# Scans for the gates' prefix sums, an earlier change of stage, an earlier turn of the gates, and three value units moved, in an eight-core transformer layer

## The chip, the cores and the metric

The program runs on the 8 cores of one Trainium2 chip. Each core has TensorE (PE; its weight loads are shown apart as PEld), VectorE (DVE), ScalarE (ACT), GpSimd (POOL) and SyncE (SP), which run their own instruction streams and wait for each other on semaphores. The metric is the device time in microseconds of the slowest core.

## The reference

One layer of a diffusion trunk: a feed-forward half step (FFN1), a token mixer (differential attention beside a bidirectional mLSTM), and a second feed-forward half step (FFN2). Each part is preceded by an RMS norm whose scale and shift come from a conditioning vector (adaLN, 9 vectors from `c @ w_ada`).

```python
def layer(x, mods, l, p, ctx):
    m = [mods[:, j][:, None, :] for j in range(N_MOD)]
    hh = rmsnorm(x, g[0]) * (1 + m[1]) + m[0]
    x = x + 0.5 * m[2] * swiglu(hh, p['ffn1_w1'][l], p['ffn1_w3'][l], p['ffn1_w2'][l])
    hh = rmsnorm(x, g[1]) * (1 + m[4]) + m[3]
    y, ctx_out = token_mixer(hh, p, l, ctx)
    x = x + m[5] * y
    hh = rmsnorm(x, g[2]) * (1 + m[7]) + m[6]
    x = x + 0.5 * m[8] * swiglu(hh, p['ffn2_w1'][l], p['ffn2_w3'][l], p['ffn2_w2'][l])
    return x, ctx_out
```

The mLSTM has 4 heads of 256 columns and chunks of tokens. Per chunk its input and forget gates give a running sum `b = cumsum(log f)`, running maxima `m_t` of the stabilised gates, and from these the decay matrix; the sums run forward for one direction and backward for the other. The attention has 8 heads of 64+64 query/key columns and 128 value columns.

## The kernel before

Every core holds its activations in SBUF as columns of tokens: three groups of 512 (group 0: 512 own prompt tokens; group 1: 256 own sample tokens and 256 of others; group 2: 512 of others).

FFN1 goes in two halves of 11 blocks of 128 hidden columns (`pe_ffn1`, `pe_gate_products`, L929). Between the blocks TensorE computes rows of the adaLN product for later (`pe_ada_rows`, L956, blocks `a4` to `a17` of `w_ada`) and turns them (L968). After each half comes the second product (L1010), in order of output blocks `oc` for half 0 and of token groups for half 1. All of these weights come over one queue that POOL issues in program order, by the table `F1LOADS`: `g` is a pair of gate weights, `a` a block of `w_ada` (1 MB), `w` the four quarters of `w2` for one half. A `g` waits until its ring slot has been used, an `a` from `a6` on until TensorE has used the block two before it.

At the end of FFN1 the second norm is made, per group: ACT squares of x (L1485), TensorE sums over partitions (`pe_norm`, L888 and L889), ACT root (L1496, L1498), DVE scale by the root (L1797) and by the conditioning (L1807), which then counts up the semaphore `hh` (4, 5, 6 for groups 0, 1, 2).

The mixer follows one list, `mixer_order()`, which every engine walks. `F` tokens ("fills", `pe_fill`, L1112, L1117, L1128) are units of the input projection: 8 matmuls of 512 or 256 columns (or 16 of 256) into a PSUM bank, `ps[n % 2]` for fill n, emptied by ACT or DVE; fill n waits until fill n-2 is emptied. `o` is the output gate (16 units, sigmoid on ACT), `q`, `k`, `v`, `x` belong to an mLSTM head, `aq`, `ak`, `av` to the attention. `GPX` and `GPO` are the gate products for the other and the own tokens; ACT makes their logarithms, DVE the running sums and maxima (`dve_gates_others`, `dve_gates_own`). `GTX` and `GTO` turn the results into columns (L1163), after ACT has made exponentials of them (L1623 to L1634). `D`, `S`, `KT`, `PF`, `ST`, `AV` are the mLSTM head's own work, `HN` and `TR` its norm and turn. In the attention `MS`, `KC`, `PM` are norms and rotation of queries and keys, `SC` scores (L1340, exponentials on ACT, L1724 to L1732), `AO` the product with the values (L1366), `SA`, `HA`, `TA` the norm and turn of the output. The loop over attention heads weaves into head h the projection of head h+1 (`attn_stream`, `paced`), among it three value units of a pair of heads where `attn_fills` has them. ACT loads a table of functions (ACT_TABLE_LOAD) when it goes between sigmoid, exponential and so on.

The running sums are made by doubling steps, each one instruction over all columns:

```python
    while sft < 768:
        ch.wait()
        ch.inc(V.tensor_tensor(X[dst], X[src], T.FX[src][:, 512 - sft:1280 - sft], ALU.add))
        src, dst, sft = dst, 3 - dst, 2 * sft
```

## Time and profile before

| | us |
|---|---|
| median of 3 runs (lowest, highest) | 1171.85 (1171.83, 1172.49) |
| the profiled execution, its own time | 1175.4 |
| span of its slowest core (core 1) | 1173.6 |
| span of its fastest core (core 6) | 1164.9 |
| PE busy, core 1 | 1057.5 (90%) |
| DVE, ACT, POOL busy, core 1 | 460.9, 386.7, 89.1 |
| DMA: 104.43 MB moved | mean 89 GB/s |

TensorE is busy nine tenths of the span, and it works through one program in order, so a change counts by how it shortens TensorE's waits (or its work). The sections of the span on core 1: adaLN and start to 102 us, FFN1 from there to 437, the mixer's projection and gates to 522, the four mLSTM heads to 676, the attention to 888, merge and output projection to 997, FFN2 to the end.

### The profile page before, as it was taken

What the parts mean: (1) busy time and instruction counts of PE and PEld (TensorE: products, weight loads), DVE (VectorE), ACT (ScalarE), POOL (GpSimd) and SP (SyncE); (2) the same over time, 40 slices, a digit from 0 to 9 for tenths busy, and PEclk for the clock granted to TensorE, in tenths of its full rate; (3) what the DMA queues carried; (4) which work ended last, traced back from release to release, by engine and by line L of the source; (5) the groups of instructions that cost most, each with busy time, mean ns of one, the idle gap of its engine ahead of it and who ended that gap; (6) DMA issues with size and microseconds to landing.
All of it is one profiled execution on the core that took longest, in us unless ns stands there. A gap on an engine that the chain in (4) does not pass through costs nothing.

```text
span 1173.6 us, 19664 instructions; the slowest of 8 cores (1164.9 to 1173.6 us)
## 1 busy us (share of the span) xinstructions
PE 1057.5 (90%) x6830; PEld 589.6 (50%) x6830; DVE 460.9 (39%) x991; ACT 386.7 (33%) x832; POOL 89.1 (8%) x167
## 2 busy tenths in 40 slices
...
DMA packets 31313, 104.43 MB, mean 89 GB/s; under 512 B 7988, under 2 KB 17332, under 8 KB 22900
## 3 DMA queue, kind: packets, MB, share of 16 engines
...
## 4 chain that ended last, share of the span: by engine, by line
PE 77%; DMA 8%; ACT 6%; DVE 4%; issue 4%; POOL 1%; another core or an unknown queue 0%; DVEq 0%; ACTq 0%; POOLq 0%
PE ps L929 13%; PE ps L1010 10%; PE ps L1049 9%; PE ps L1128 9%; PE ps L1430 7%; PE ps L1069 5%; DMA arena<-w_ada 4%; PE ps L1117 4%; DMA wring<-f1w 4%; PE ps L909 4%; PE ps L1112 4%; PE ps L1366 3%; ACT arena L1732 2%; PE ps L1340 2%; PE ps L1444 2%
## 5 line engine op out<-in xcount | busy, mean ns | idle before, releaser
L929 PE MATMUL ps<-hh,wring 128*128 128x512 bf16 x864 | 192.6, 383 | 0.0
L1861 DVE TENSOR_TENSOR arena<-arena,ps 128x512 bf16<-128x512 f32 (+1 forms) x110 | 69.5, 634 | 276.3 <-PE ps L929 173.9
L1522 ACT ACTIVATE arena<-ps 128x512 f32<-128x512 f32 (+1 forms) x110 | 60.9, 555 | 307.5 <-PE ps L929 197.6
L1128 PE MATMUL ps<-hh,wring 128*128 128x512 bf16 (+1 forms) x704 | 136.9, 343 | 5.3 <-ACT arena L1560 2.3
L929 PEld LDWEIGHTS ps<-hh,wring 128*128 128x128 bf16 x864 | 84.3, 99 | 106.6 <-issue 10.5
L1049 PE MATMUL ps<-hh,wring 128*128 128x512 bf16 (+1 forms) x704 | 114.9, 326 | 0.9 <-DVE arena L1861 0.9
L1010 PE MATMUL ps<-arena 128*128 128x512 bf16 x528 | 114.8, 379 | 0.0
L1128 PEld LDWEIGHTS ps<-hh,wring 128*128 128x128 bf16 x704 | 65.9, 98 | 62.2 <-issue 13.7
L1049 PEld LDWEIGHTS ps<-hh,wring 128*128 128x128 bf16 x704 | 68.8, 98 | 46.5 <-issue 1.4
L1010 PEld LDWEIGHTS ps<-arena 128*128 128x128 bf16 x528 | 51.6, 98 | 62.0 <-issue 0.4
L1117 PE MATMUL ps<-wring,hh 128*128 128x256 bf16 x576 | 69.9, 276 | 0.1
L1869 DVE SCALAR_TENSOR_TENSOR x<-ps,modG,x 128x512 f32<-128x512 f32 (+1 forms) x48 | 29.6, 618 | 98.1 <-PE ps L1010 50.7
L1117 PEld LDWEIGHTS ps<-wring,hh 128*128 128x128 bf16 x576 | 55.3, 99 | 9.6 <-issue 1.4
L1069 PE MATMUL ps<-arena 128*128 128x256 bf16 (+1 forms) x352 | 57.4, 326 | 0.0
L909 PE MATMUL ps<-hh,wring 128*128 128x512 bf16 x192 | 45.3, 399 | 11.7 <-DMA wring<-f1w 11.7
L1732 ACT ACTIVATE arena<-ps,arena 128x256 bf16<-128x256 f32 x128 | 50.0, 475 | 13.8 <-PE ps L1340 13.8
L1340 PE MATMUL ps<-arena 64*128 64x256 bf16 x256 | 39.0, 289 | 11.1 <-ACT arena L1727 4.0
L1112 PE MATMUL ps<-wring,hh 128*128 128x512 bf16 x192 | 46.3, 386 | 0.0
L1069 PEld LDWEIGHTS ps<-arena 128*128 128x128 bf16 x352 | 34.4, 98 | 22.8
L1485 ACT ACTIVATE nm_sqb<-x 128x1024 bf16<-128x1024 f32 (+1 forms) x24 | 19.5, 835 | 76.0 <-DVE x L1869 20.2
L1366 PE MATMUL ps<-arena 128*128 128x129 bf16 x512 | 38.6, 239 | 1.3 <-DVE arena L2229 0.7
L1366 PEld LDWEIGHTS ps<-arena 128*128 128x128 bf16 x512 | 34.5, 108 | 7.2 <-issue 7.2
...
## 6 DMA issues: line engine op xcount, KB each, us to landing
...
```

The lines of the kernel that those rows point to most:

```text
L909: inst = E.matmul(T.ps[2 * (i % 3) + w][:, 0:512], wj[:, kc, :], T.hh[:, g, kc, :], start=(kc == 0), stop=(kc == KC - 1))
L929: inst = E.matmul(ps[:, 0:n], wv[:, kc, j * 128:(j + 1) * 128], T.hh[:, g, kc, 0:n], start=(kc == 0), stop=(kc == KC - 1))
L1010: inst = E.matmul(T.ps[out % 6][:, 0:512], wv[:, fc, (oc % 2) * 128:(oc % 2 + 1) * 128], g3[:, fc, g * 512:(g + 1) * 512], start=(fc == 0) ...
L1049: inst = E.matmul(T.ps[2 * (idx % 3) + w][:, 0:n], wv[:, kc, j * 128:(j + 1) * 128], T.hh[:, g, kc, 0:n], start=(kc == 0), stop=(kc == KC ...
L1069: inst = E.matmul(T.ps[n % 6][:, 0:w], wv[:, fc, (oc % 2) * 128:(oc % 2 + 1) * 128], g3[:, fc, g * 512:g * 512 + w], start=(fc == 0), stop ...
L1112: inst = E.matmul(ps[:], hv(T, kc, 768 + u[2] * 128, 128), wv[:, kc, :], start=(kc == 0), stop=(kc == KC - 1))
L1117: inst = E.matmul(ps[:, i * 256:(i + 1) * 256], hv(T, kc, (2 * u[2] + i) * 128, 128), wv[:, kc, c0:c0 + 256], start=(kc == 0), stop=(kc == ...
L1128: inst = E.matmul(ps[:, 0:w], wv[:, kc, c0:c0 + 128], hv(T, kc, t0, w), start=(kc == 0), stop=(kc == KC - 1))
L1366: inst = E.matmul(T.ps[3 + c][:, qt * 256:qt * 256 + 129], ex[:, c, kt, qt * 128:(qt + 1) * 128], v, start=(kt == 0), stop=(kt == nkt - 1))
L1430: inst = E.matmul(ps[:, 0:n], wv[:, kc, c0:c0 + 128], hv(T, kc, t0, n) if act is None else act[:, kc, t0:t0 + n], start=(kc == 0), stop=(k ...
L1732: inst = A.activation(out=T.Es[:, c, kt], in_=ps[:, j * 256:(j + 1) * 256], func=AF.Exp, scale=T.kcol[h % 2][:, 2 * kt + c:2 * kt + c + 1])
L1861: V.tensor_tensor(dst, T.sil[idx % 2][:, 0:n], T.ps[2 * (idx % 3) + 1][:, 0:n], ALU.mult).then_inc(S.mul, 1)
```

## The change

1. **Loads of FFN1.** `w` is split: `w0` and `w1` load quarters 0 and 1 of `w2`, new entries `v0` and `v1` quarters 2 and 3, `v0` later than `w0`. `a6` goes ahead of `g2`, `a9` ahead of `g3`, `a14` ahead of `g5`.
2. **Change of stage.** At the end of FFN1 the sums of groups 0 and 1 are made after `oc` 2 instead of `oc` 5, ACT squares pairs of `oc` as they come, and DVE scales in halves between the residuals of `oc` 3 to 6 instead of in one piece after `oc` 7. Group 2's sums stand behind the first fill instead of ahead of it. The `o` units go by group: four of 512 columns and then four of 256, twice. The first four have a bank each (`ps` 0, 1, 3, 4), and only the first and the fifth wait for `hh`.
3. **Scans.** Each doubling loop of the gates is one `tensor_tensor_scan` (for the backward maxima over a reversed view).
4. **Turn of the gates.** `GTX` and `GTO` come straight behind head 0's `v` units; the 8 `q` and `k` units of head 1 that stood ahead of them go into the stream of mLSTM head 0, which now has 17 units instead of 9.
5. **Value units.** `av` 0 to 2 of pair 1 leave the stream that is woven into attention head 0, and stand among `MS`, `KC` and `PM` of head 0 at the end of the mLSTM. POOL's copies and SP's stores of two of them move with them.

```diff
-            [("F", "av", (h + 1) // 2, i) for i in ((0, 1, 2) if h % 2 else (3, 4, 5)) if 0 < h < 7])
+            [("F", "av", (h + 1) // 2, i) for i in ((0, 1, 2) if h % 2 else (3, 4, 5)) if 1 < h < 7])
...
-    o = [("F", "o", c, g) for c in range(8) for g in range(2)]
-    out = o[:8] + [("GPX",), ("GPO",)] + o[8:] + F(of_head(0, "qkv")) + F(of_head(1, "qk")) + [("GTX",), ("GTO",)]
+    o = [("F", "o", c, g) for b in range(2) for g in range(2) for c in range(4 * b, 4 * b + 4)]
+    out = o[:8] + [("GPX",), ("GPO",)] + o[8:] + F(of_head(0, "qkv")) + F(of_head(1, "qk"))[:0] + [("GTX",), ("GTO",)]
...
-    rest = [F(of_head(1, "vx")), F(of_head(2, "qkvx")), F(of_head(3, "qkvx")), first]
+    rest = [F(of_head(1, "qkvx"))[0:], F(of_head(2, "qkvx")), F(of_head(3, "qkvx")), first]
...
-    out += [("HN", 3), v[0], v[1], ("TR", 3, 0), ("TR", 3, 1), ("MS", 0, "q0"), ("MS", 0, "k0"), v[2], ("MS", 0, "q1"), ("KC", 0),
-            ("PM", 0, "q1"), ("PM", 0, "k1"), ("PM", 0, "k2")]
+    w = [("F", "av", 1, i) for i in range(3)]
+    out += [("HN", 3), v[0], v[1], ("TR", 3, 0), ("TR", 3, 1), ("MS", 0, "q0"), v[2], ("MS", 0, "k0"), w[0], ("MS", 0, "q1"), ("KC", 0),
+            ("PM", 0, "q1"), w[1], ("PM", 0, "k1"), ("PM", 0, "k2"), w[2]]
...
-F1LOADS = ("g0", "a4", "g1", "a5", "w0", "g2", "a6", "a7", "a8", "g3", "a9", "a10", "a11", "g4", "w1", "a12", "a13",
-           "g5", "a14", "a15", "a16", "a17")
+F1LOADS = ("g0", "a4", "g1", "a5", "w0", "a6", "g2", "a7", "v0", "a8", "a9", "g3", "a10", "a11", "g4", "w1", "v1", "a12", "a13",
+           "a14", "g5", "a15", "a16", "a17")
...
-            pool_w2_load(k, n)
+            pool_w2_load(k, n, (0, 1) if what[0] == "w" else (2, 3))
...
-            if hf == 1 and g > 0 and oc == 5:
+            if hf == 1 and g > 0 and oc == 2:
                 pe_norm(k, 3 + g - 1, 512)
-    pe_norm(k, 5, 512)
...
-    ps = T.ps[n % 2]
-    if n >= 2:
-        e, c = FILL_AT[FILLS[n - 2]]
+    ps = fill_bank(T, n)
+    if n >= 4:
+        e, c = FILL_AT[FILLS[n - 4 if n < 6 else n - 2]]
         E.wait_ge(S.pa if e == "A" else S.pv, c)
     else:
 
-        E.wait_ge(S.res, 48)
-        E.wait_ge(S.hh, 4 + n)
+        E.wait_ge(S.res, (43, 44, 46, 47)[n])
+    if n in (0, 4):
+        E.wait_ge(S.hh, 4 + n // 4)
...
+def fill_bank(T, n):
+
+    return T.ps[(0, 1, 3, 4)[n] if n < 4 else n % 2]
...
-    for i in range(4):
+    for i in parts:
+        if x1 is not None:
+            A.wait_ge(S.res, x1 + 2 * (i + 1))
...
+            if t[1:] == FILLS[1]:
+                pe_norm(k, 5, 512)
             pe_fill(k, t[1:])
...
-            if hf == 1 and g > 0 and oc == 7:
-                dve_norm_scale(k, 3 + g - 1, g - 1, False)
-                dve_norm_mod(k, 3 + g - 1, g - 1, 512, 1)
+            if hf == 1 and g > 0 and oc in (3, 4):
+                dve_norm_scale(k, 3 + g - 1, g - 1, False, (oc - 3,))
+            if hf == 1 and g > 0 and oc in (5, 6):
+                dve_norm_mod(k, 3 + g - 1, g - 1, 512, 1, (oc - 5,))
...
-    while sft < 768:
-        ch.wait()
-        ch.inc(V.tensor_tensor(X[dst], X[src], T.FX[src][:, 512 - sft:1280 - sft], ALU.add))
-        src, dst, sft = dst, 3 - dst, 2 * sft
-    P = T.FX[src]
+    ch.wait()
+    ch.inc(V.tensor_tensor_scan(X[1], T.onesf[0:64, 0:1].to_broadcast([64, 768]), X[0], 0.0, ALU.mult, ALU.add))
+    P = T.FX[1]
```

Three places show how instructions move. The first is POOL's queue from the first loads of FFN1 on (L699 and L700 are blocks of `w_ada`, L692 and L693 pairs of gate weights, L708 and L709 quarters of `w2`). Before:

```order
L687 DMA wring<-f1w 128x1024 x8
L699 DMA arena<-w_ada 128x4096
L692 DMA wring<-f1w 128x4096 x2
L699 DMA arena<-w_ada 128x4096
L708 DMA arena<-f1w 128x2816 x4
L692 DMA wring<-f1w 128x3072 x2
L699 DMA arena<-w_ada 128x4096 x3
L692 DMA wring<-f1w 128x4096 x2
```

And in the changed kernel, from the same place on:

```order
L688 DMA wring<-f1w 128x1024 x8
L700 DMA arena<-w_ada 128x4096
L693 DMA wring<-f1w 128x4096 x2
L700 DMA arena<-w_ada 128x4096
L709 DMA arena<-f1w 128x2816 x2
L700 DMA arena<-w_ada 128x4096
L693 DMA wring<-f1w 128x3072 x2
L700 DMA arena<-w_ada 128x4096
L709 DMA arena<-f1w 128x2816 x2
L700 DMA arena<-w_ada 128x4096 x2
L693 DMA wring<-f1w 128x4096 x2
```

Two quarters of `w2` have moved behind two blocks of `w_ada` and a pair of gate weights, and `a6` and `a9` stand ahead of the gate weights that they stood behind.

The second place is TensorE's change from FFN1 to the mixer (L1010, L1011: second product of FFN1; L888 to L890: sums of the norm of group 2; L1128, L1129: fills of `o`). Before:

```order
L1010 MATMUL ps4<-arena 128x512 x11
L1010 MATMUL ps5<-arena 128x512 x11
L888 MATMUL pst1<-nm_sqb0,onesb 128x512
L889 MATMUL pst1<-nm_sqb0,onesb 128x512
L888 MATMUL pst1<-nm_sqb1,onesb 128x512
L889 MATMUL pst1<-nm_sqb1,onesb 128x512
L888 MATMUL pst1<-nm_sqb2,onesb 128x512
L889 MATMUL pst1<-nm_sqb2,onesb 128x512
L888 MATMUL pst1<-nm_sqb3,onesb 128x512
L889 MATMUL pst1<-nm_sqb3,onesb 128x512
L1128 MATMUL ps0<-hh,wring0 128x512 x8
L1128 MATMUL ps1<-hh,wring0 128x256 x8
```

And in the changed kernel, from the same second product on:

```order
L1011 MATMUL ps5<-arena 128x512 x11
L1129 MATMUL ps0<-hh,wring0 128x512 x8
L889 MATMUL pst1<-nm_sqb0,onesb 128x512
L890 MATMUL pst1<-nm_sqb0,onesb 128x512
L889 MATMUL pst1<-nm_sqb1,onesb 128x512
L890 MATMUL pst1<-nm_sqb1,onesb 128x512
L889 MATMUL pst1<-nm_sqb2,onesb 128x512
L890 MATMUL pst1<-nm_sqb2,onesb 128x512
L889 MATMUL pst1<-nm_sqb3,onesb 128x512
L890 MATMUL pst1<-nm_sqb3,onesb 128x512
L1129 MATMUL ps1<-hh,wring0 128x512 x8
L1129 MATMUL ps3<-hh,wring0 128x512 x8
```

One fill of 512 columns has moved ahead of the sums of group 2, and the fills behind them are of 512 columns too, each into its own bank.

The third place is TensorE at the end of the mLSTM, from the first norm of attention head 0 on (L1294, L1303: `MS`; L1309, L1318: `KC`; L1302, L1311: `PM`; L1117, L1118: value units; L1128, L1129: query and key units of head 1). Before:

```order
L1294 MATMUL pst0<-nm_sqb0,a_blk 128x512
L1294 MATMUL pst1<-nm_sqb0,a_blk 128x512
L1117 MATMUL ps0<-wring0,hh 128x256 x16
L1294 MATMUL pst0<-nm_sqb2,a_blk 128x256
L1309 MATMUL pst1<-a_blk,nm_sqb1 128x2 x8
L1302 MATMUL pst0<-nm_sqb2,a_perm 128x256
L1302 MATMUL pst1<-nm_sqb3,a_perm 128x512
L1302 MATMUL pst0<-nm_sqb3,a_perm 128x512
L1128 MATMUL ps1<-hh,wring1 128x512 x8
L1128 MATMUL ps0<-hh,wring1 128x512 x8
```

And in the changed kernel:

```order
L1303 MATMUL pst0<-nm_sqb0,a_blk 128x512
L1118 MATMUL ps0<-wring0,hh 128x256 x16
L1303 MATMUL pst1<-nm_sqb0,a_blk 128x512
L1118 MATMUL ps1<-wring0,hh 128x256 x16
L1303 MATMUL pst0<-nm_sqb2,a_blk 128x256
L1318 MATMUL pst1<-a_blk,nm_sqb1 128x2 x8
L1311 MATMUL pst0<-nm_sqb2,a_perm 128x256
L1118 MATMUL ps0<-wring0,hh 128x256 x16
L1311 MATMUL pst1<-nm_sqb3,a_perm 128x512
L1311 MATMUL pst0<-nm_sqb3,a_perm 128x512
L1118 MATMUL ps1<-wring0,hh 128x256 x16
L1129 MATMUL ps0<-hh,wring1 128x512 x8
```

The one value unit has become four, between the norms and the rotations, and the query and key units of head 1 come behind them.

## Rows read from the trace of the kernel before

**Rows 1.** Span and mean granted TensorE clock of two cores.

```profile
core 1: 1173.6 us, clock 0.975
core 6: 1164.9 us, clock 0.966
```

**Rows 2.** PE's waits, core 1, 95 to 200 us: total, times, longest.

```profile
PE pst L956 <- DMA arena<-w_ada: 7.4, 2, 5.7
```

**Rows 3.** The same for core 6.

```profile
PE pst L956 <- DMA arena<-w_ada: 0.8, 1, 0.8
```

**Rows 4.** PE in order of time, core 1: start, duration, what, idle before.

```profile
113.93 10.53 PE L929 MATMUL ps<-hh,wring 128*128 128x512 bf16 x48
...
130.93 1.02 PE L956 MATMUL pst<-arena,silu_c 128*2 128x512 bf16 x8 [5.68 <-DMA arena<-w_ada]
131.89 12.60 PE L929 MATMUL ps<-hh,wring 128*128 128x512 bf16 x48
```

**Rows 5.** POOL's issues in order of time: start, duration, what, idle before.

```profile
102.22 1.06 POOL L692 DMA_DIRECT2D wring<-f1w  x2 [89.56 <-PE ps L909]
103.26 0.54 POOL L699 DMA_DIRECT2D arena<-w_ada  x1
```

**Rows 6.** A stretch of 5 us; the last two columns are DMA share and GB/s.

```profile
120.00:125.00 5.00, 5.00 (x28) 2.73 (x27) 1.11 (x2) 0.63 (x2) 0.00 (x0) 1.00 1.01 172
```

**Rows 7.** PE in order of time, end of FFN1 to the gates' turn.

```profile
432.21 4.91 PE L1010 MATMUL ps<-arena 128*128 128x512 bf16 x22
439.32 0.38 PE L888 MATMUL pst<-nm_sqb,onesb 128*128 128x512 bf16 x1 [2.21 <-ACT nm_sqb L1485]
...
442.55 0.63 PE L889 MATMUL pst<-nm_sqb,onesb 128*128 128x512 bf16 x1
...
455.61 1.92 PE L1142 MATMUL ps<-hh,arena 128*64 128x512 bf16 x16
...
465.18 19.76 PE L1128 MATMUL ps<-hh,wring 128*128 128x512 bf16 x112 [1.45 <-ACT arena L1560]
484.99 5.40 PE L1117 MATMUL ps<-wring,hh 128*128 128x256 bf16 x48
...
501.52 0.65 PE L1163 MATMUL pst<-idf,arena 64*128 64x64 f32 x7
504.81 0.98 PE L1163 MATMUL pst<-idf,arena 64*128 64x64 f32 x7 [2.64 <-ACT arena L1634]
```

**Rows 8.** DVE in order of time: norm of group 2, doubling steps, last result.

```profile
449.60 2.67 DVE L1807 TENSOR_SCALAR hh<-hh,modA,modB 128x512 bf16<-128x512 bf16 x8
...
463.21 10.45 DVE L1931 TENSOR_TENSOR arena<-arena 64x768 f32<-64x768 f32 x10
...
494.88 0.15 DVE L1993 SCALAR_TENSOR_TENSOR arena<-arena 64x1 f32<-64x1 f32 x1
```

**Rows 9.** ACT in order of time, ahead of the gates' turn.

```profile
490.49 0.59 ACT L1566 CAST arena<-ps 128x512 bf16<-128x512 f32 x1 [1.16 <-PE ps L1117]
...
496.32 1.28 ACT L1623 ACT_TABLE_LOAD   x1
...
498.46 0.39 ACT L1624 ACTIVATE arena<-arena 64x128 f32<-64x128 f32 x1
```

**Rows 10.** PE in order of time, attention head 0.

```profile
689.02 0.86 PE L1340 MATMUL ps<-arena 64*128 64x256 bf16 x4 [0.83 <-ACT arena L1724]
690.35 1.03 PE L1128 MATMUL ps<-hh,wring 128*128 128x256 bf16 x8 [0.47 <-DVE arena L2031]
...
709.47 4.51 PE L1366 MATMUL ps<-arena 128*128 128x129 bf16 x48
```

**Rows 11.** PE in order of time, attention heads 5 and 6.

```profile
839.68 2.89 PE L1366 MATMUL ps<-arena 128*128 128x129 bf16 x48
...
846.39 0.40 PE L1340 MATMUL ps<-arena 64*128 64x256 bf16 x4
...
866.00 4.77 PE L1366 MATMUL ps<-arena 128*128 128x129 bf16 x48
```

More of the change, by code:

```diff
@@ L699, in pool_ada_load, with pool_w2_load @@
     G.dma_start(out=T.aw[b % 2][:].rearrange("p k n -> p (k n)"), in_=k.I["w_ada"][b]).then_inc(S.aw[b % 2], 16)
-def pool_w2_load(k, hf):
+def pool_w2_load(k, hf, quarters):
     G, T, S, I = k.nc.gpsimd, k.T, k.S, k.I
-    for q in range(4):
+    for q in quarters:
         if hf:
@@ L1129, in pe_fill @@
     inst.then_inc(S.pj, 1)
+def fill_bank(T, n):
+    return T.ps[(0, 1, 3, 4)[n] if n < 4 else n % 2]
 def pe_gates_others(k):
     T, S, E = k.T, k.S, k.nc.tensor
+    E.wait_ge(S.res, 48)
     E.wait_ge(S.hh, 6)
@@ L1469, in pe_program, with act_norm_squares @@
     pe_ffn2(k)
-def act_norm_squares(k, j, g, own, res=None):
+def act_norm_squares(k, j, g, own, res=None, parts=range(4), x1=None):
     T, S, A = k.T, k.S, k.nc.scalar
-    for i in range(4):
+    for i in parts:
+        if x1 is not None:
+            A.wait_ge(S.res, x1 + 2 * (i + 1))
         sqv = T.sqb[i][:].rearrange("p (c n) -> p c n", c=2)
@@ L1549, in act_fill @@
     n = FILLS.index(u)
-    ps = T.ps[n % 2]
+    ps = fill_bank(T, n)
     A.wait_ge(S.pj, n + 1)
@@ L1778, in act_program @@
     for g in range(3):
-        A.wait_ge(S.res, 24 + 8 * (g + 1))
-        act_norm_squares(k, 3 + g, g, False)
+        act_norm_squares(k, 3 + g, g, False, x1=24 + 8 * g)
         act_norm_root(k, 3 + g, 512)
@@ L1786, in act_program, with dve_norm_scale, dve_norm_mod @@
     act_ffn2(k)
-def dve_norm_scale(k, j, g, own):
+def dve_norm_scale(k, j, g, own, halves=(0, 1)):
     T, S, V = k.T, k.S, k.nc.vector
     V.wait_ge(S.nrt, j + 1)
+    a, b = 4 * halves[0], 4 * halves[-1] + 4
     for x, o, n in xpieces(T, g, own):
-        inst = V.tensor_tensor(T.hh[:, g, :, o:o + n], x[:], T.rstd[j % 2][:, o:o + n].unsqueeze(1).to_broadcast([128, KC, n]), ALU.mult)
-    inst.then_inc(S.nrx, 1)
-def dve_norm_mod(k, j, g, n, ni):
+        inst = V.tensor_tensor(T.hh[:, g, a:b, o:o + n], x[:, a:b, :], T.rstd[j % 2][:, o:o + n].unsqueeze(1).to_broadcast([128, b - a, n]), ALU.mult)
+    if halves[-1] == 1:
+        inst.then_inc(S.nrx, 1)
+def dve_norm_mod(k, j, g, n, ni, halves=(0, 1)):
     T, S, V = k.T, k.S, k.nc.vector
@@ L1805, in dve_norm_mod @@
     w = WHICH[g]
-    for kc in range(KC):
+    for kc in range(4 * halves[0], 4 * halves[-1] + 4):
         inst = V.tensor_scalar(T.hh[:, g, kc, 0:n], T.hh[:, g, kc, 0:n], T.modA[:, ni, kc, w:w + 1], T.modB[:, ni, kc, w:w + 1],
                                ALU.mult, ALU.add)
-    inst.then_inc(S.hh, 1)
+    if halves[-1] == 1:
+        inst.then_inc(S.hh, 1)
 def dve_norm_half(k, i):
@@ L1927, in dve_gates_others @@
     ch.inc(V.tensor_tensor(X[0], X[0], mu, ALU.mult))
-    src, sft, dst = 0, 1, 1
-    while sft < 768:
-        ch.wait()
-        ch.inc(V.tensor_tensor(X[dst], X[src], T.FX[src][:, 512 - sft:1280 - sft], ALU.add))
-        src, dst, sft = dst, 3 - dst, 2 * sft
-    P = T.FX[src]
+    ch.wait()
+    ch.inc(V.tensor_tensor_scan(X[1], T.onesf[0:64, 0:1].to_broadcast([64, 768]), X[0], 0.0, ALU.mult, ALU.add))
+    P = T.FX[1]
     ch.wait()
@@ L1964, in dve_gates_own @@
     V.wait_ge(S.g_lo, 1)
-    src, sft, dst = 0, 1, 1
-    while sft < 256:
-        ch.inc(V.tensor_tensor(T.FO[dst][:, 128:384], T.FO[src][:, 128:384], T.FO[src][:, 128 - sft:384 - sft], ALU.add))
-        ch.wait()
-        src, dst, sft = dst, 3 - dst, 2 * sft
-    P = T.FO[src]
+    ch.inc(V.tensor_tensor_scan(T.FO[1][:, 128:384], T.onesf[0:64, 0:1].to_broadcast([64, 256]), T.FO[0][:, 128:384], 0.0, ALU.mult, ALU.add))
+    ch.wait()
+    P = T.FO[1]
     ch.inc(V.tensor_copy(T.g1[:, 8:9], P[:, 383:384]))
```

8 lines of the change are left out of this document (5 added, 3 removed).

## The prediction

> **What bounds the kernel.** I began with the spans of the cores. They differ by 8.7 us [rows 1], so what the slowest core alone loses is worth as much as what all lose. Then I read TensorE's waits by stage. TensorE is busy nine tenths of the time and works in one order; its waits in the stages touched here are few and each names who is late. In FFN1's first half core 1 waits 7.4 us for blocks of `w_ada` [rows 2], core 6 only 0.8 [rows 3]. At the change from FFN1 to the mixer it waits for squares of the norm (2.21) and for ACT, which empties the first fills (1.45), and at the gates' turn for ACT again (2.64) [rows 7]. In the attention ACT's exponentials and TensorE are about even, as the small waits on both show [rows 10]. I count against the profiled execution: 1175.4 us, with a span of 1173.6; the timed runs have a median of 1171.85, 3.55 less.
>
> **Loads of FFN1.** POOL issues the gate weights `g2` at 102.22 and `a6` behind them at 103.26 [rows 5]. `a6` lands just before 130.93, where TensorE has waited 5.68 us [rows 4]. The DMA engines are full all that time, at 172 GB/s [rows 6]: 28.7 us x 0.172 MB are 4.9 MB, of which `g2` (1.57) and `a6` (1.05) are 2.6, so that 2.3 MB of older loads stood ahead. These are mostly the four quarters of `w2` (0.72 MB each). In the changed kernel two quarters (1.44 MB) and `g2` are no longer ahead of `a6`: (2.3 - 1.44 + 1.05) / 0.172 = 11 us, and it lands near 115, ten before the 125.25 at which it is needed. The other wait (7.4 - 5.7 = 1.7) was for `a9` behind `g3`; `a9` now goes first. Behind the longer wait the next block of 48 matmuls ran partly at the lower clock, 12.60 where 10.53 is usual [rows 4], 2.1 more. Core 1 so gains 7.4 + 2.1 = 9.5. Core 6 lost 0.8 and cannot gain more, and its span less 0.8 is 1164.1: the slowest core cannot come down by more than 9.5 either. I take **-9.5** in the profiled execution. In the timed runs the waits may have been shorter, since part of the 3.55 us may lie in this stretch, which DMA limits; their gain lies between 9.5 - 3.55 = 6 and 9.5. What could be late next is `a8`, which now queues behind the two quarters: `g2`, `a7` and the quarters follow `a6` (1.57 + 1.05 + 1.44 MB, 24 us, to 139), `a8` then to 145, and it is needed three blocks after 125.25, at about 159. The quarters themselves are needed in the second product, after 182.
>
> **Change of stage.** A matmul of 512 columns costs 0.215 (22 in 4.91), so a fill of 512 is 1.73, one of 256 is 0.87; pairs of the two kinds in turn take 2.82 (seven in 19.76), 0.2 more than their sum, since each waits for ACT to empty the bank [rows 7]. The second product ends at 437.1 in both. Now a fill runs at once, 8 sums (1.7) behind it find all but the last pair of squares made, then three fills of 512 and four of 256: 437.1 + 1.7 + 1.7 + 5.2 + 3.5 = 449.3, where the gate product began at 455.61 before. It also needs group 2 scaled; that ended at 449.60 + 2.67 = 452.27 [rows 8], 9.1 after the sums (442.55 + 0.63), and now the sums end at 440.6, which gives 449.7. So -5.9 up to here. The fill that waits for ACT, behind the logarithms and the sigmoid's table, started at 465.18, 9.6 after the gate product; now that is 459.3, and a little more because POOL and DVE, who prepare the logarithms, finish behind the products: 459.5, 5.7 earlier. The grouping saves another 1.5 over the rest of `o` (7.0 for 8.5). **-7.2**. Bounds: -5.5 if the grouping brings nothing, -8 if ACT keeps up. The half scales on DVE stand between residuals; TensorE has six banks, 14 us, until it would notice.
>
> **Scans.** No scan is in the trace. Below, it costs what one doubling step over 768 columns costs (10.45 / 10 = 1.05), above, what all ten do [rows 8]. It is hardly on the path: the last result of the chains was ready at 495.03 [rows 8], and with everything 6 us earlier even the doubling steps would have it at 489; ACT wants it for the second turn, at about 487.5 (below). So between 0 and +1.5; I take 0, since a single pass over the columns is nearer to one step than to ten. The Trainium skill, "DVE: opcode table, instruction layouts, handler registers and perf-mode slots", section 6, says that the built-in scan runs at half throughput; by that, an estimate of about 1.8 us for the long one, and the sum stays.
>
> **Turn of the gates.** ACT emptied the last `v` unit at 490.49 (0.59), loaded its table only at 496.32 (1.28), and had both exponentials at 498.85, while TensorE still ran head 1's `q` and `k`; at 501.52 TensorE found them ready [rows 9, 7]. Now the turn comes straight behind `v`, at 490.39 - 7.2 = 483.2: TensorE waits for 0.1 + 0.59 of emptying and 498.85 - 496.32 = 2.5 of table and exponentials, 3.2, and turns at the lower clock (0.98 for 0.65). The wait of 2.64 behind it stays (ACT begins on the second chain's results at about 487.5). **+3.5**. Bounds: 2.5 (some of ACT's work overlaps) and 5 (the clock stays low into the fills behind). The eight units cost in head 0 what they cost here, 501.52 - 490.39 = 11.1: 0. POOL's next weight load moves with the last of them, 40 us before head 2 wants it.
>
> **Value units.** Three cost 5.40 [rows 7]. At the end of the mLSTM TensorE's small waits between norms and rotations, some 1.4 us, take part of them in, so the first scores come 4.0 later. But DVE empties the last of them behind the rotations of `k1` and `k2`, and the second unit of head 1 needs that bank; DVE is late for such a bank already (0.47) [rows 10]. That adds up to 2: +4.0 to +6.0. What is queued behind are all scores of head 0. In attention head 0 the units leave, but ACT paces there: from the second scores to the long value product it took 20.45 (689.02 to 709.47) [rows 10], and head 6, which has no value units, took 19.6 (846.39 to 866.00) [rows 11]. So 0.85 by this nearest row; 5.4 if TensorE paced it. The span of the edit is -1.4 to +5.2; I take **+3**, nearer to head 6. POOL's copies and SP's stores of two units are done before head 2 needs them. Head 6 shows something else: with gaps in TensorE's work the long product took 4.77, against 2.89 behind head 5. The Trainium skill, "TensorE: Matmul & The Clock Gate", section "Why this matters for your kernels", says that gaps between bursts of matmuls bring the clock down; that speaks against taking matmuls out of head 0. Head 0's long product took 4.51 already, so I add nothing to the sum, but a rival below.
>
> **Sum.** -9.5 - 7.2 + 0 + 3.5 + 3 = -10.2: the profiled execution comes to 1165.2. For the timed runs I halve the doubt on the first term (8 instead of 9.5): -8.7, and 1171.85 - 8.7 = 1163.15, **1163**.
>
> **Rivals.**
> - The stall moves. `a8` behind the quarters, or the waits come from memory shared among cores and not from the order. Speaks for it: the engines are full. Against: 14 us of margin. It gives back the whole first term: 1171.2.
> - Low clock in attention head 0. With 5.4 us of matmuls gone, the rest (about 15 of 20 us) may run at half clock, of which ACT hides most; 4 us more than counted, 1167.
> - Lighter edits. ACT and TensorE overlap at the turn (+2.5), the value units give their 5.4 back (-1.4), the loads gain 9.5: -9.5 - 8 + 2.5 - 1.4 = -16.4, 1155.5.
> - Slower: the scan itself. If it costs far more per column than a doubling step, GTO waits. ACT wants the last result at 487.5, and doubling steps would have it at 489, with 10.45 in the long ones and about as much again in the short. To end 2.3 us above before, it must come 11 after 487.5: four scans over 1536 columns in 31 us, 20 ns per column, against 1.05 / 768 = 1.4 ns in a step. 1174 and up. Only the lack of a row speaks for it.
>
> **Chances.** 0.2% is 2.3 us, about what a measurement of this kernel can tell from no change. Forecast 0.71 (1157 to 1167), low clock 0.10, lighter 0.08, stall moves 0.07, slower 0.04. Faster is 0.71 + 0.10 + 0.08 = 0.89, same 0.07, slower 0.04. The range of 1156.5 to 1169 leaves out part of the lighter case, the moved stall and the slow scan.
>
> **What the profile will show.** No wait of TensorE on `w_ada` after 100 us, and cores within 4 us of each other; the gate product 18.5 us after the second product's end before, 12.6 after; each long scan well under 10 us; two waits around the turn, 3 and 2.6; attention head 0's scores 4 to 6 us further behind the last mLSTM head's turn, and head 0 itself only about 1 us shorter. I am wrong if the waits on `w_ada` stay, or if head 0 shrinks by 5.

## The result and the profile after

The changed kernel takes 1163.22 us (median of 4 runs, 1162.38 to 1164.02) where the kernel before took 1171.84: a ratio of 0.9928, 95% interval 0.9911 to 0.9945. Timed again beside the first experiments it came to 0.9920 (0.9908 to 0.9933). The forecast was 1163. Some runs of a kernel are in a slower state and are left out of all medians and ratios here, so that the changed kernel beside the first experiments stands at 1163.26, where two expectations below still count with 1164.4 and with +6.6 for the value units. The profiled execution has a span of 1161.3 us, 12.3 less than that of before. Its cores now stand 2.9 us apart; before, they were 8.7 apart [rows 1].

Span and granted clock of the slowest core and of the fastest core, changed kernel:

```profile
core 0: 1161.3 us, clock 0.964
...
core 2: 1158.4 us, clock 0.966
```

TensorE's waits of core 0 from 95 to 200 us (what waited, on what, total, times, longest). No wait on `w_ada` is left, on this core or on the other seven; [rows 2] has 7.4 us of it for core 1:

```profile
PE ps L930 <- issue: 0.5, 3, 0.2
```

TensorE in order of time, from the end of FFN1 to the turn of the gates, as in [rows 7]. Line numbers have moved: L1011 is the second product, L1129 and L1118 the fills, L1149 the gate product, L1170 the two halves of the turn.

```profile
411.91 12.03 PE L1011 MATMUL ps<-arena 128*128 128x512 bf16 x54
423.78 1.89 PE L1129 MATMUL ps<-hh,wring 128*128 128x512 bf16 x8
...
427.23 8.85 PE L1129 MATMUL ps<-hh,wring 128*128 128x512 bf16 x56
436.52 1.92 PE L1149 MATMUL ps<-hh,arena 128*64 128x512 bf16 x16 [0.43 <-DVE hh L1819]
...
446.29 18.47 PE L1129 MATMUL ps<-hh,wring 128*128 128x512 bf16 x110 [0.80 <-ACT arena L1571]
464.81 5.40 PE L1118 MATMUL ps<-wring,hh 128*128 128x256 bf16 x48
473.57 0.62 PE L1170 MATMUL pst<-idf,arena 64*128 64x64 f32 x7 [3.36 <-ACT arena L1635]
476.83 0.98 PE L1170 MATMUL pst<-idf,arena 64*128 64x64 f32 x7 [2.64 <-ACT arena L1645]
```

DVE's scans, in order of time (the third of 256 columns, L1989, took 0.68 too), and the end of its chains:

```profile
444.33 1.75 DVE L1943 TENSOR_TENSOR_SCAN arena<-onesf,arena 64x768 f32<-64x768 f32 x1
...
452.64 0.68 DVE L1976 TENSOR_TENSOR_SCAN arena<-onesf,arena 64x256 f32<-64x256 f32 x1
...
454.85 0.68 DVE L1988 TENSOR_TENSOR_SCAN arena<-arena 32x256 f32<-32x256 f32 x1
...
459.30 0.42 DVE L2009 TENSOR_TENSOR arena<-arena 64x256 bf16<-64x256 f32 x1
```

TensorE from the last mLSTM head's turn (L1293) to the first scores (L1349) and head 0's long value product (L1375):

```profile
654.69 0.83 PE L1293 MATMUL pst<-idb,arena 128*128 128x128 bf16 x12 [3.51 <-DVE arena L2166]
657.41 3.62 PE L1118 MATMUL ps<-wring,hh 128*128 128x256 bf16 x16 [1.89 <-DVE arena L2174]
...
673.19 1.89 PE L1129 MATMUL ps<-hh,wring 128*128 128x512 bf16 x8 [2.46 <-DVE arena L2029]
675.01 0.40 PE L1349 MATMUL ps<-arena 64*128 64x256 bf16 x4
...
695.91 4.74 PE L1375 MATMUL ps<-arena 128*128 128x129 bf16 x48
```

From these rows and their fellows, stage by stage on each kernel's slowest core (core 1 before, core 0 after):

| stretch | before | after | difference |
|---|---|---|---|
| span's start to the first gate product of FFN1 behind 100 us (L929, L930) | 102.1 | 100.4 | -1.7 |
| from there to FFN1's second product | 91.9 | 80.7 | -11.2 |
| from there to the end of FFN1 | 243.0 | 242.8 | -0.2 |
| end of FFN1 to the gate product of the mixer | 18.5 | 12.6 | -5.9 |
| gate product of the mixer to the end of head 0's `v` | 34.8 | 33.7 | -1.1 |
| end of `v` to the last mLSTM head's turn | 183.9 | 184.5 | +0.6 |
| that turn to the first scores | 13.5 | 20.3 | +6.8 |
| first scores to head 1's long value product | 49.0 | 48.4 | -0.6 |
| the rest | 436.8 | 437.9 | +1.1 |

The loads and the change of stage bring more than the whole gain; the value units give a third of that back (6.8 less 0.6); the early turn, with two waits of 6.0 us in sight, of which 3.4 are new, costs 0.6 here. The table compares one core with one core: the profiled execution of before was 3.6 above the median of its timed runs, and its core 1 lost 7.4 us to `w_ada` where the other cores lost 0.8 to 9.5. What each part is worth in time is read from the runs below.

### The profile page after: what moved, and what is told of

Same layout as the page of the kernel before. It is cut to its first block, busy times and chain, and to the rows that moved or that the text cites. A ratio compares the mean times of both kernels' runs of the same rounds, so it can differ in the third digit from the quotient of the medians.

```text
span 1161.3 us, 19524 instructions; the slowest of 8 cores (1158.4 to 1161.3 us)
## 1 busy us (share of the span) xinstructions
PE 1042.9 (90%) x6726; PEld 590.3 (51%) x6830; DVE 445.3 (38%) x964; ACT 387.0 (33%) x832; POOL 89.0 (8%) x167
## 4 chain that ended last, share of the span: by engine, by line
PE 79%; DMA 5%; ACT 5%; DVE 5%; issue 4%; POOL 1%; DVEq 0%; ACTq 0%; POOLq 0%
PE ps L930 16%; PE ps L1011 10%; PE ps L1129 8%; PE ps L1049 8%; PE ps L1439 7%; PE ps L1069 5%; PE ps L1118 4%; DMA wring<-f1w 4%; PE ps L1113 4%; PE ps L910 3%; PE ps L1375 3%; PE ps L1349 2%; ACT arena L1743 2%; PE ps L1453 2%; DMA wring<-f2w 1%
## 5 line engine op out<-in xcount | busy, mean ns | idle before, releaser
L930 PE MATMUL ps<-hh,wring 128*128 128x512 bf16 x846 | 186.9, 379 | 1.8 <-issue 1.1
L1129 PE MATMUL ps<-hh,wring 128*128 128x512 bf16 (+1 forms) x678 | 133.0, 340 | 7.4 <-DVE arena L2029 2.5
L930 PEld LDWEIGHTS ps<-hh,wring 128*128 128x128 bf16 x864 | 83.5, 98 | 103.6 <-issue 5.6
L1049 PE MATMUL ps<-hh,wring 128*128 128x256 bf16 (+1 forms) x692 | 114.3, 325 | 2.1 <-DVE arena L1874 0.9
L1011 PE MATMUL ps<-arena 128*128 128x512 bf16 x516 | 113.8, 379 | 0.8 <-issue 0.2
L1129 PEld LDWEIGHTS ps<-hh,wring 128*128 128x128 bf16 x704 | 65.7, 98 | 59.2 <-issue 10.9
L1011 PEld LDWEIGHTS ps<-arena 128*128 128x128 bf16 x528 | 51.6, 98 | 62.0 <-issue 0.4
L1118 PE MATMUL ps<-wring,hh 128*128 128x256 bf16 x576 | 70.4, 277 | 2.7 <-DVE arena L2174 1.9
L1882 DVE SCALAR_TENSOR_TENSOR x<-ps,modG,x 128x512 f32<-128x512 f32 (+1 forms) x48 | 29.6, 617 | 92.1 <-PE ps L1069 47.4
L1118 PEld LDWEIGHTS ps<-wring,hh 128*128 128x128 bf16 x576 | 55.7, 99 | 9.9 <-issue 1.3
L910 PE MATMUL ps<-hh,wring 128*128 128x512 bf16 x187 | 43.2, 388 | 11.8 <-DMA wring<-f1w 10.5
L1349 PE MATMUL ps<-arena 64*128 64x256 bf16 x256 | 40.2, 297 | 11.4 <-ACT arena L1743 4.5
L1375 PE MATMUL ps<-arena 128*128 128x129 bf16 x512 | 39.6, 243 | 1.5 <-DVE arena L2236 0.7
L1375 PEld LDWEIGHTS ps<-arena 128*128 128x128 bf16 x512 | 35.5, 110 | 7.7 <-issue 7.7
```

The source lines that it names most:

```text
L910: inst = E.matmul(T.ps[2 * (i % 3) + w][:, 0:512], wj[:, kc, :], T.hh[:, g, kc, :], start=(kc == 0), stop=(kc == KC - 1))
L930: inst = E.matmul(ps[:, 0:n], wv[:, kc, j * 128:(j + 1) * 128], T.hh[:, g, kc, 0:n], start=(kc == 0), stop=(kc == KC - 1))
L1011: inst = E.matmul(T.ps[out % 6][:, 0:512], wv[:, fc, (oc % 2) * 128:(oc % 2 + 1) * 128], g3[:, fc, g * 512:(g + 1) * 512], start=(fc == 0) ...
L1049: inst = E.matmul(T.ps[2 * (idx % 3) + w][:, 0:n], wv[:, kc, j * 128:(j + 1) * 128], T.hh[:, g, kc, 0:n], start=(kc == 0), stop=(kc == KC ...
L1118: inst = E.matmul(ps[:, i * 256:(i + 1) * 256], hv(T, kc, (2 * u[2] + i) * 128, 128), wv[:, kc, c0:c0 + 256], start=(kc == 0), stop=(kc == ...
L1129: inst = E.matmul(ps[:, 0:w], wv[:, kc, c0:c0 + 128], hv(T, kc, t0, w), start=(kc == 0), stop=(kc == KC - 1))
```

## The experiments

Each run is timed in 5 rounds beside the kernel before. The first four runs of the table shared a chip, so did the next four and the last three. "Below before" is the median of a run less that of the kernel before on the same chip (1172.72, 1172.55 and 1172.84), in us; differences between runs are taken in this column.

| run | what it has | median | below before | ratio to before, 95% |
|---|---|---|---|---|
| after_again | all five parts | 1163.26 | 9.5 | 0.9920 (0.9908 to 0.9933) |
| units_back | value units in the attention | 1157.79 | 14.9 | 0.9869 (0.9856 to 0.9882) |
| turn_late | turn behind head 1's `q`, `k` | 1164.55 | 8.2 | 0.9927 (0.9915 to 0.9939) |
| no_scans | doubling loops | 1165.00 | 7.7 | 0.9932 (0.9918 to 0.9945) |
| loads_only | before + loads | 1164.23 | 8.3 | 0.9934 (0.9919 to 0.9949) |
| loads_stage | before + loads, stage | 1159.76 | 12.8 | 0.9891 (0.9878 to 0.9905) |
| unit_in_wait | units_back, third unit in a wait | 1156.09 | 16.5 | 0.9858 (0.9845 to 0.9872) |
| turn_covered | after, `q` fills at the turn | 1166.84 | 5.7 | 0.9952 (0.9938 to 0.9966) |
| late_scans | before + loads, stage, scans | 1157.91 | 14.9 | 0.9876 (0.9862 to 0.9890) |
| k_cover | units_back, `k` fills at the turn | 1151.80 | 21.0 | 0.9824 (0.9810 to 0.9838) |
| k_cover_unit | k_cover and unit_in_wait | 1149.56 | 23.3 | 0.9812 (0.9792 to 0.9832) |

**The changed kernel with one part undone.**

> The changed kernel as it is, timed beside the three below so that they can be compared with it on one chip. 1163.2 us, 0.7% below the kernel before; every theory expects the same here.

The value units put back:

```diff
-            [("F", "av", (h + 1) // 2, i) for i in ((0, 1, 2) if h % 2 else (3, 4, 5)) if 1 < h < 7])
+            [("F", "av", (h + 1) // 2, i) for i in ((0, 1, 2) if h % 2 else (3, 4, 5)) if 0 < h < 7])
...
-    out += [("HN", 3), v[0], v[1], ("TR", 3, 0), ("TR", 3, 1), ("MS", 0, "q0"), v[2], ("MS", 0, "k0"), w[0], ("MS", 0, "q1"), ("KC", 0),
-            ("PM", 0, "q1"), w[1], ("PM", 0, "k1"), ("PM", 0, "k2"), w[2]]
+    out += [("HN", 3), v[0], v[1], ("TR", 3, 0), ("TR", 3, 1), ("MS", 0, "q0"), ("MS", 0, "k0"), v[2], ("MS", 0, "q1"), ("KC", 0),
+            ("PM", 0, "q1"), ("PM", 0, "k1"), ("PM", 0, "k2")]
```

> The changed kernel with the three value units of the second pair back in attention head 0 (and the first pair's last unit back where it stood). The prediction priced the move at +3 (span -1.4 to +5.2), so it expects 1163.2 - 3 = 1160.2. The trace of the changed kernel reads +6.2 (from the last mLSTM head's turn to head 1's long value product 68.7 us after, 62.5 before, since the first scores come 6.8 later and head 0 itself is only 0.8 shorter): 1157.0, with the wait of 2.46 on a bank that DVE empties gone. If the units had paid for themselves in the attention, the time would stay at 1163.

Measured 5.5 below the changed kernel, nearer to the 6.2 of the trace than to the 3 of the prediction. The two stretches of each kernel show why. The columns are stretch and length, busy time (and count) of PE, PEld, DVE, ACT and POOL, granted clock, DMA share, GB/s. First scores to head 0's long product, and the stretch ahead of it, changed kernel:

```profile
675.00:695.90 20.90, 14.61 (x90) 6.11 (x90) 11.04 (x27) 18.30 (x41) 2.19 (x3) 0.77 0.55 80
654.70:675.00 20.30, 15.17 (x104) 10.36 (x106) 13.53 (x21) 4.09 (x8) 5.38 (x8) 0.83 0.92 127
```

The same two with the units back:

```profile
668.70:690.40 21.70, 17.96 (x139) 10.08 (x139) 14.00 (x33) 17.66 (x41) 4.42 (x6) 1.00 0.93 121
655.20:668.70 13.50, 10.22 (x58) 5.59 (x58) 9.10 (x15) 3.97 (x8) 3.12 (x5) 0.75 0.52 88
```

With the units in head 0, TensorE (17.96) and ACT (17.66) are about equally busy in 21.70 us; without them ACT's 18.30 of 20.90 is the larger share. Taking the 48 matmuls of the units out therefore shortens the stretch by 0.8 only; TensorE, busy 14.61 where it was 17.96, runs at a granted clock of 0.77 where it had 1.00. At the end of the mLSTM ACT has little to do (4.09 of 20.30), and TensorE's work there stands ahead of all scores, 6.8 us more: 4.95 of work (15.17 for 10.22) and 1.85 of idle time (5.13 for 3.28).

The early turn undone:

```diff
-    out = o[:8] + [("GPX",), ("GPO",)] + o[8:] + F(of_head(0, "qkv")) + F(of_head(1, "qk"))[:0] + [("GTX",), ("GTO",)]
+    out = o[:8] + [("GPX",), ("GPO",)] + o[8:] + F(of_head(0, "qkv")) + F(of_head(1, "qk")) + [("GTX",), ("GTO",)]
...
-    rest = [F(of_head(1, "qkvx"))[0:], F(of_head(2, "qkvx")), F(of_head(3, "qkvx")), first]
+    rest = [F(of_head(1, "vx")), F(of_head(2, "qkvx")), F(of_head(3, "qkvx")), first]
```

> The changed kernel with the turn of the gates back behind head 1's eight q and k fills (scans kept). The prediction priced the early turn at +3.5 and expects 1163.2 - 3.5 = 1159.7. The trace reads only +0.5 (from the end of head 0's v to the last head's turn 184.5 us after, 183.9 before): TensorE waits 3.4 more at the turn, but four small waits of head 0 on DVE and ACT, 2.8 together, have gone, since head 0 has 17 fills between its steps and not 9. That expects 1162.7, with the four waits back and the wait of 3.4 gone.

1.3 above the changed kernel, with intervals that overlap: no gain from the late turn, where the prediction's price expected 3.5. TensorE's waits from 487 to 545 us, in which head 0 lies, with the late turn:

```profile
PE pst L1245 <- DVE arena L2147: 0.9, 1, 0.9
PE pst L1245 <- ACT stage L1675: 0.9, 1, 0.9
PE ps L1129 <- DVE arena L2046: 0.7, 1, 0.7
PE pst L1245 <- ACT arena L1672: 0.6, 1, 0.6
PE pst L1259 <- DVE arena L2113: 0.4, 1, 0.4
```

The stretch of the changed kernel from 478 to 540 has none of them. The three on L1245 and the one on L1259 add up to 2.8; the one on L1129 stands in the changed kernel too, later. In head 0 the eight fills cover waits that only become visible when the fills are elsewhere.

The scans undone (the first of them; the others in the same way, by the loops of before):

```diff
-    ch.wait()
-    ch.inc(V.tensor_tensor_scan(X[1], T.onesf[0:64, 0:1].to_broadcast([64, 768]), X[0], 0.0, ALU.mult, ALU.add))
-    P = T.FX[1]
+    src, sft, dst = 0, 1, 1
+    while sft < 768:
+        ch.wait()
+        ch.inc(V.tensor_tensor(X[dst], X[src], T.FX[src][:, 512 - sft:1280 - sft], ALU.add))
+        src, dst, sft = dst, 3 - dst, 2 * sft
+    P = T.FX[src]
```

> The changed kernel with the doubling loops in place of the four scans. The prediction priced the scans at 0 (0 to +1.5 lost without them): 1163.2 to 1164.7. By the trace of the changed kernel the scans took 1.75, 0.68 and twice 0.68, so the loops add 8.7 + 3.4 + 6.3 = 18.4 to DVE's chains, which end at 459.7 there: 478.1, and ACT wants the last result at 474.7, since the turn now comes early. That expects a second wait at the turn of 2.6 + 3.4 = 6.0 and 1166.6. If other work hid it, 1163.2.

Measured +1.7, with intervals that overlap; the prediction's bound was 1.5, and my 3.4 was too much. The chains did end some 19 later, at 478.9, but ACT wants an earlier result of them, not the last. ACT and then TensorE at the second half of the turn:

```profile
476.73 0.41 ACT L1641 COPY arena<-arena 64x256 f32<-64x256 f32 x1 [1.07 <-DVE arena L2007]
```

```profile
478.85 0.98 PE L1170 MATMUL pst<-idf,arena 64*128 64x64 f32 x7 [3.81 <-ACT arena L1645]
```

ACT waits 1.07 for L2007, so TensorE's wait grows from 2.64 to 3.81, by 1.2, and no further.

**The parts built up from the kernel before.** The loads alone:

```diff
-F1LOADS = ("g0", "a4", "g1", "a5", "w0", "g2", "a6", "a7", "a8", "g3", "a9", "a10", "a11", "g4", "w1", "a12", "a13",
-           "g5", "a14", "a15", "a16", "a17")
+F1LOADS = ("g0", "a4", "g1", "a5", "w0", "a6", "g2", "a7", "v0", "a8", "a9", "g3", "a10", "a11", "g4", "w1", "v1", "a12", "a13",
+           "a14", "g5", "a15", "a16", "a17")
```

> The kernel before with the new order of the loads alone. The prediction priced it at -8 in timed runs (6 to 9.5): 1164.7 beside a kernel before at 1172.7, with no wait on w_ada after 100 us and all cores within 4 us. What the other terms measured leaves -8.5 for it (total -8.5, of which the change of stage -7.0, scans and early turn 0, value units +6.6 nearly cancel): 1164.2. If the waits came from memory shared among cores, they stay: 1171.2 or more.

1164.23, 8.3 below the kernel before, with spans of 1158.2 to 1162.5 and no wait on `w_ada` on any core. The stage on top of it (`pe_norm` at `oc == 2`, halves of scale and modulation, `o` by groups, `fill_bank`):

```diff
-            if hf == 1 and g > 0 and oc == 5:
+            if hf == 1 and g > 0 and oc == 2:
...
-    o = [("F", "o", c, g) for c in range(8) for g in range(2)]
+    o = [("F", "o", c, g) for b in range(2) for g in range(2) for c in range(4 * b, 4 * b + 4)]
```

> The same with the spread change of stage added (the norm and scale steps earlier, o by groups, four banks); doubling loops, late turn and value units in the attention as before. The prediction priced the step at -7.2 (-5.5 to -8), the trace of the changed kernel reads -7.0 from the end of FFN1 to the end of head 0's v: 1157.5, level with the run that had only the value units put back (1157.8). If part of the gain came from the scans or the early turn, it is above that run by that part.

1159.76: 4.5 gained, not 7. Behind FFN1 the 7 are there (from its end to the start of `v` 40.8 to 41.0 us on the eight cores, 47.6 to 48.6 with the loads alone); behind that 2 are lost (from the start of `v` to the last mLSTM head's turn 190.2 to 191.9 us, 188.9 to 189.3 with the loads alone). DVE, and TensorE behind it:

```profile
477.69 0.42 DVE L2015 TENSOR_TENSOR arena<-arena 64x256 bf16<-64x256 f32 x1
478.14 1.02 DVE L2052 CAST arena<-ps 128x512 bf16<-128x512 f32 x2
```

```profile
479.09 2.76 PE L1128 MATMUL ps<-hh,wring 128*128 128x512 bf16 x15 [0.88 <-DVE arena L2052]
481.78 0.65 PE L1169 MATMUL pst<-idf,arena 64*128 64x64 f32 x7
485.06 0.98 PE L1169 MATMUL pst<-idf,arena 64*128 64x64 f32 x7 [2.64 <-ACT arena L1644]
485.97 6.26 PE L1112 MATMUL ps<-wring,hh 128*128 128x512 bf16 x16
```

The doubling steps end at 478.11, and straight behind them on DVE come the emptyings of head 1's `k` fills (L2052): TensorE waits 0.88 for a bank. The 16 matmuls of the two fills behind the turn (the next expectation calls them 16 fills) take 6.26 here and 4.75 to 6.38 on the eight cores, where the kernel before took 4.81 and k_cover below 3.63. Hence the scans on top, with the turn late and the units in the attention:

> Loads, stage and scans, with the late turn and with the value units in the attention: the run of loads and stage plus the scans alone, and the run with the units put back minus the early turn alone. In the run without scans DVE's chains ended at 478.1, and behind them on DVE stood the emptyings of head 1's k fills: TensorE waited 0.9 for a bank and the 16 fills behind the turn took 6.3 where 4.8 is usual. With the scans both should go: 1159.8 - 2.0 = 1157.8, no wait ahead of the turn. If the early turn had brought those 2 us, it stays at 1159.8.

2.1 better than loads_stage (the intervals of the two ratios overlap; no_scans gave 1.7 for the scans in another way) and level with units_back, which has the early turn besides: the scans bring what there is, the early turn nothing. The wait for the bank has gone (0.18 of issue is left), but the 16 matmuls took 6.25 again on this core (3.63 to 6.39 on the eight). So 0.7 of the 2.1 is seen in a wait; the other 1.4 stays open, since it differs from core to core and stands in no one row:

```profile
477.89 2.76 PE L1128 MATMUL ps<-hh,wring 128*128 128x512 bf16 x15 [0.18 <-issue]
...
484.77 6.25 PE L1112 MATMUL ps<-wring,hh 128*128 128x512 bf16 x16
```

**Towards a faster version.** Fills to cover the waits at the turn, first `q` fills:

```diff
-    out = o[:8] + [("GPX",), ("GPO",)] + o[8:] + F(of_head(0, "qkv")) + F(of_head(1, "qk"))[:0] + [("GTX",), ("GTO",)]
+    out = o[:8] + [("GPX",), ("GPO",)] + o[8:] + F(of_head(0, "qkv")) + F(of_head(1, "qk"))[:2] + [("GTX",)] + F(of_head(1, "qk"))[2:4] + [("GTO",)]
...
-    rest = [F(of_head(1, "qkvx"))[0:], F(of_head(2, "qkvx")), F(of_head(3, "qkvx")), first]
+    rest = [F(of_head(1, "qkvx"))[4:], F(of_head(2, "qkvx")), F(of_head(3, "qkvx")), first]
```

> The changed kernel with two of head 1's q and k fills ahead of the turn's first half and two between its halves; the other four stay in head 0. The two waits of TensorE at the turn (3.4 and 2.6) should be filled with 3.5 and 2.8 of fills, while head 0 keeps 13 fills between its steps. If the waits are what the early turn costs, the time falls by 6.0 less what small waits of head 0 return (0 to 2.8): 1164.4 - 4.6 = 1159.8 (1158.4 to 1161.2). If head 0 gives back all that the turn saves, as it did between the late and the early turn, 1164.

1166.84, 3.8 slower than the changed kernel. ACT of core 1, and TensorE:

```profile
471.07 0.60 ACT L1573 ACTIVATE arena<-ps 128x512 bf16<-128x512 f32 x1 [1.15 <-PE ps L1129]
471.94 0.38 ACT L1573 ACTIVATE arena<-ps 128x256 bf16<-128x256 f32 x1 [0.28 <-PE ps L1129]
472.34 1.28 ACT L1634 ACT_TABLE_LOAD   x1
```

```profile
475.00 0.98 PE L1170 MATMUL pst<-idf,arena 64*128 64x64 f32 x7 [3.16 <-ACT arena L1635]
475.92 5.21 PE L1129 MATMUL ps<-hh,wring 128*128 128x512 bf16 x16
...
483.61 0.62 PE L1170 MATMUL pst<-idf,arena 64*128 64x64 f32 x7 [2.48 <-ACT arena L1645]
```

ACT empties `q` fills, and it does so in its own order ahead of the table load and the exponentials, so the exponentials start after the fills. The two waits moved and stayed (3.16 or 3.17, and 2.48, on all eight cores). The two fills (16 matmuls) between them took 2.77 on cores 3 and 7, and 4.39 to 5.26 on the other six, where the clock fell (granted 0.53 in these fills on core 1, 1.00 on core 3). Cores 3 and 7 came to spans of 1159.1 and 1158.8, as in the changed kernel; the others to 1161.1 to 1164.1. So ACT's order kept the waits, and the slower cores are those on which the clock fell. `k` fills of head 1 are emptied by DVE, which the scans have left idle:

```diff
-    out = o[:8] + [("GPX",), ("GPO",)] + o[8:] + F(of_head(0, "qkv")) + F(of_head(1, "qk"))[:0] + [("GTX",), ("GTO",)]
+    out = o[:8] + [("GPX",), ("GPO",)] + o[8:] + F(of_head(0, "qkv")) + F(of_head(1, "k"))[:2] + [("GTX",)] + F(of_head(1, "k"))[2:] + [("GTO",)]
...
-    rest = [F(of_head(1, "qkvx"))[0:], F(of_head(2, "qkvx")), F(of_head(3, "qkvx")), first]
+    rest = [F(of_head(1, "qvx")), F(of_head(2, "qkvx")), F(of_head(3, "qkvx")), first]
```

> The run with the value units put back, with two of head 1's k fills ahead of the turn's first half and two between the halves. When q fills stood there, ACT emptied them in its order ahead of its exponentials and the wait only moved (3.2 and 2.5 left). The k fills are emptied by DVE, which is idle there. Expected: the first wait falls from 3.4 to about 0.7, the second from 2.6 to near 0, head 0 with 13 fills gives back 0 to 1.5: 1157.8 - 5.3 = 1152.5 to 1154. If head 0 gives back all, 1157.8; if the gap in TensorE's work at the turn was not what mattered but ACT's order, the two waits stay.

1151.80, 6.1 better than units_back. TensorE at the turn:

```profile
470.50 2.76 PE L1128 MATMUL ps<-hh,wring 128*128 128x512 bf16 x16
474.02 0.62 PE L1169 MATMUL pst<-idf,arena 64*128 64x64 f32 x7 [0.76 <-ACT arena L1634]
474.57 2.77 PE L1128 MATMUL ps<-hh,wring 128*128 128x512 bf16 x16
477.28 0.65 PE L1169 MATMUL pst<-idf,arena 64*128 64x64 f32 x7
477.86 3.63 PE L1112 MATMUL ps<-wring,hh 128*128 128x512 bf16 x16
```

The waits are 0.76 and nothing, and the 16 matmuls behind run at full clock (3.63), on all eight cores. The turn's early place gains time once it has this cover. The third unit of the first pair, last:

```diff
-    out += [("HN", 3), v[0], v[1], ("TR", 3, 0), ("TR", 3, 1), ("MS", 0, "q0"), ("MS", 0, "k0"), v[2], ("MS", 0, "q1"), ("KC", 0),
+    out += [v[0], v[1], ("HN", 3), v[2], ("TR", 3, 0), ("TR", 3, 1), ("MS", 0, "q0"), ("MS", 0, "k0"), ("MS", 0, "q1"), ("KC", 0),
```

> The run with the value units put back in the attention, and besides the first pair's last three units before the last head's turn with the head norm's DVE step behind the second of them, so that the third is made while TensorE waits 3.5 for that norm. There DVE idles 2.1 ahead of the norm, so the first two units are emptied for nothing. Expected: the wait falls from 3.5 to about 1.8, and the 3.6 that the third unit took at the lower clock behind the turn go: between -1.9 (what is left behind the turn waits on DVE and ACT anyway) and -3.6 against 1157.8: 1154.2 to 1155.9. If DVE is what is late there in any order, no change: 1157.8.

1156.09, 1.5 better than units_back (the intervals overlap), less than the 1.9 to 3.6 expected. The unit stands in the wait, and the wait falls from 3.51 to 1.40; what was queued behind the turn waits on DVE instead (2.14 where it was 1.51):

```profile
654.88 1.91 PE L1117 MATMUL ps<-wring,hh 128*128 128x256 bf16 x16 [0.20 <-DVE arena L2028]
...
658.19 0.83 PE L1292 MATMUL pst<-idb,arena 128*128 128x128 bf16 x12 [1.40 <-DVE arena L2165]
661.16 0.59 PE L1302 MATMUL pst<-nm_sqb,a_blk 128*128 128x512 bf16 x1 [2.14 <-DVE arena L2173]
```

> Both improvements together: k fills at the turn and the first pair's third unit made while TensorE waits for the head norm. If they add, 1156.1 - 5 = 1151, 1.8% below the kernel before; if they share a gain, 1153.

1149.56, a ratio of 0.9812 (0.9792 to 0.9832): below both kernels, 1.9% below before and, by the two ratios (0.9812 / 0.9920), 1.1% below the changed one. Within the noise the two gains add: 6.1 + 1.5 = 7.6, and 8.4 were measured against units_back.

## Why the prediction came out

The time came out to 0.2 us, but by luck: misses cancelled. The early turn was counted 3.5 too dear and the value units 2.5 too cheap, and the stage and the scans together 0.6 too good. In timed runs:

| part | predicted | measured | by |
|---|---|---|---|
| loads | -8 | -8.3 | loads_only to before |
| change of stage | -7.2 | -4.5 | loads_stage to loads_only |
| scans | 0 | -2.1 | late_scans to loads_stage |
| early turn | +3.5 | 0.0 | units_back to late_scans |
| value units | +3 | +5.5 | after_again to units_back |

- **Loads: right.** `a6`, `a9` and `a14` ahead of the gate weights removed every wait on `w_ada` and evened the cores. The stall did not move to `a8`. In the profile the stretch gave 11.2, 1.7 more than counted: I charged the lower clock only in the block behind the longer wait, but the block behind the shorter one took 11.48 where 10.53 is usual, and the small products of `w_ada` behind both waits took 1.02 and 1.03 where 0.60 is usual. Over the whole of 102 to 131 us the DMA engines moved 162 GB/s, not the 172 of the 5 us in [rows 6]; that shifts the counted landing of `a6` by 1 us and changes nothing.
- **Change of stage: right in its place.** Gate product 12.6 behind the second product, as forecast; 7.0 to the end of `v` where 7.2 was forecast. Part of it is kept only with the scans: alone it is worth 4.5, with them 6.6.
- **Scans: the failed step is "It is hardly on the path".** I asked only when ACT wants the chains' last result. With the early turn that was nearly the whole of it: the loops cost 1.7 there (no_scans), against a bound of 1.5, though ACT wants an earlier result than the last. With the late turn they cost 2.1 in another way, which the count left out: behind the chains on DVE stand the emptyings of head 1's `k` fills, and TensorE waits 0.88 for one of these banks once the stage has been made shorter. The scan's own price was inside the bounds, 1.75 for 768 columns, between one step (1.05) and ten (10.45). The Trainium skill, "DVE: opcode table, instruction layouts, handler registers and perf-mode slots", section 6, says that the scan runs at half throughput. The trace agrees: the scan took 2.1 ns a column and an element-wise step 1.0 (last section), and the prediction's estimate of 1.8 from that page is near the 1.75.
- **Early turn: the failed step is "The eight units cost in head 0 what they cost here, 501.52 - 490.39 = 11.1: 0".** Both waits came as forecast (3.36 for 3.2, and 2.64); the first half of the turn ran at full clock on core 0 (0.62, where 0.98 was counted). But in head 0 the units cover waits of 2.8, which the count left out. As it stood, the early turn moved waits and lost nothing.
- **Value units: the failed step is "I take **+3**, nearer to head 6".** By the row of head 6 alone the sum was 4.0 to 6.0 less 0.85; I moved it towards a head paced by TensorE. Head 0 shortened by 0.6 to 0.8 as that row said, and the first scores came 6.8 later, above the 4.0 to 6.0. There the misjudged term is the waits: the small ones were to take in 1.4 of the units' 5.40 and the bank that DVE empties behind the rotations was to cost up to 2, at most 0.6 more idle time; TensorE waited 2.46 for that bank, and its idle time grew by 1.85. The work grew by 4.95, less than the 5.40 counted. With 6.2 in the profile the truth lay above the span of -1.4 to +5.2; the 5.5 in time is above it too, by less than the noise.
- **Low clock in head 0 (a rival): the clock fell, the 4 us did not come.** The granted clock up to the long product fell to 0.77 where it was 1.00 with the units, and TensorE there waited up to 3.23 us at once. The Trainium skill, "TensorE: Matmul & The Clock Gate", section "Why this matters for your kernels", warns of gaps between bursts of matmuls; the trace agrees on the clock. The stretch still came out 0.8 shorter, and since ACT alone is busy 18.30 of its 20.90, a faster TensorE could have saved 2.6 at most. The long product behind it took 4.74, and 4.51 in the kernel before [rows 10]: it had run at the lower clock already.
- **Lighter edits, moved stall, slow scan:** the first was nearer on the turn and wrong on the value units; the others did not occur.
